# Sums of squares of q and k as two single-pass products, with low parts from GpSimd and a later prompt-bias load

**Trace summary.** The page is one execution under the profiler, slowest core; times in us unless marked ns, Lnnn a source line. Parts: engine busy times, 40 slices in busy tenths (PEclk is TensorE's granted clock), DMA queues, the critical chain, the costliest instruction groups (busy, mean ns, idle before and its releaser), DMA issues.

```text
span 3184.8 us, 49149 instructions
## 1 busy us (share of the span) xinstructions
PE 3109.1 (98%) x18878; PEld 2790.1 (88%) x18878; DVE 2304.3 (72%) x3553; ACT 1907.5 (60%) x3127; POOL 185.2 (6%) x191
## 2 busy tenths in 40 slices
PE   6999999996999999999999999999999999999998
PEld 5777766775999999999999999999999999999997
DVE  6789848457777777677777777777777777777775
ACT  6244478444666666666566666566666666665664
POOL 0000000001010101010101011010101010101000
PEclk9999999997999999999999999999999999999999
DMA  9321266436575757475757666665757574757562
GB/s 345 125 77 56 87 209 223 146 113 265 212 260 200 280 199 291 185 284 217 272 223 257 227 246 251 245 245 217 256 208 284 199 276 185 293 208 283 214 245 96
DMA packets 140940, 692.77 MB, mean 218 GB/s; under 512 B 11040, under 2 KB 48432, under 8 KB 116912
## 3 DMA queue, kind: packets, MB, share of 16 engines
q1 hardware_dynamic: 131680, 663.55, 55.9%
q0 software_dynamic: 8128, 25.17, 3.2%
q10 hardware_dynamic: 912, 1.00, 0.2%
HBM read 650.35 MB, written 39.34 MB: 217 GB/s over the span
## 4 chain that ended last, share of the span: by engine, by line
PE 76%; DVE 1%; DMA 0%; issue 0%; POOL 0%; POOLq 0%; DVEq 0%
PE psG L1855 34%; PE psG L1857 16%; PE psY L1874 5%; PE psY L1877 5%; PE psY L1875 5%; PE psY L1876 5%; PE psY L1878 5%; DMA xg<-xhat_d,isel 0%; DVE idxu L1349 0%; DVE affT L1352 0%; DVE vals L1346 0%; DVE xst L2174 0%; PE psG L1831 0%; POOL out L1920 0%; DVE yp L2122 0%
## 5 line engine op out<-in xcount | busy, mean ns | idle before, releaser
L1855 PE MATMUL psG<-xe,w_gu_hi_part 128*128 128x384 f32 x5632 | 1619.6, 358 | 2.7 <-DVE xe L2184 2.7
L1857 PE MATMUL psG<-xe,w_gu_lo_part 128*128 128x192 f32 x5632 | 1411.4, 251 | 0.0
L1857 PEld LDWEIGHTS psG<-xe,w_gu_lo_part 128*128 128x128 f32 x5632 | 1076.1, 191 | 13.1
L1855 PEld LDWEIGHTS psG<-xe,w_gu_hi_part 128*128 128x128 f32 x5632 | 1058.5, 188 | 16.5 <-DVE xe L2184 3.1
L2097 DVE TENSOR_TENSOR w_gu_lo_part<-raw_gu,w_gu_hi_part 128x1024 fp32r<-128x1024 f32 x704 | 859.9, 1224 | 119.3 <-ACT w_gu_hi_part L1979 119.3
L1979 ACT ACTIVATE w_gu_hi_part<-raw_gu 128x1024 fp32r<-128x1024 f32 x704 | 739.4, 1053 | 13.5 <-DMA raw_gu<-in_w_gu 13.5
L2007 ACT ACTIVATE low<-psG 128x384 f32<-128x384 f32 x352 | 172.8, 491 | 693.9 <-PE psG L1857 693.8
L2132 DVE TENSOR_TENSOR gu<-psG,low 128x384 f32<-128x384 f32 x352 | 195.9, 557 | 495.1 <-ACT low L2007 495.1
L2102 DVE TENSOR_TENSOR w_dn_lo_part<-raw_dn,w_dn_hi_part 128x1024 fp32r<-128x1024 f32 x352 | 431.0, 1224 | 1.5 <-ACT w_dn_hi_part L1990 1.2
L1990 ACT ACTIVATE w_dn_hi_part<-raw_dn 128x1024 fp32r<-128x1024 f32 x352 | 368.0, 1046 | 3.6 <-PE psY L1878 3.6
L1874 PE MATMUL psY<-w_dn_hi_part,hs 128*128 128x512 f32 x704 | 282.6, 401 | 0.0
(11 more groups left out here) (222 smaller groups left out, 3013.9 us busy)
## 6 DMA issues: line engine op xcount, KB each, us to landing
raw_gu<-in_w_gu SPq DMA_DIRECT2D x176, 2048.0 KB, 7.9
raw_dn<-in_w_down SPq DMA_DIRECT2D x176, 1024.0 KB, 8.9
shared<-in_ada_w SPq DMA_DIRECT2D x8, 2048.0 KB, 8.7
w_raw<-in_w_in SPq DMA_DIRECT2D x20, 512.0 KB, 5.5
bias<-in_bias SPq DMA_DIRECT2D x6, 1536.0 KB, 14.7
shared<-in_ada_pairs SPq DMA_DIRECT2D x4, 2048.0 KB, 16.7
qk_d<-shared SPq DMA_DIRECT2D x8, 768.0 KB, 3.8
qk<-qk_d SPq DMA_DIRECT2D x8, 768.0 KB, 7.8
```

What stands on the lines that cost most here:

```text
L1855: pe.matmul(bank[:, 0:2 * CAP], wh, xe[:, k, :, :].rearrange("p a b -> p (a b)"), start=(k == 0), stop=False, skip_group_check=True)
L1857: mm = pe.matmul(bank[:, 0:CAP], wl, xe[:, k, 0, :], start=False, stop=(k == KD - 1), skip_group_check=True)
```

**Old kernel.**

| what | value |
|---|---|
| time, median of 3 runs (lowest to highest) | 3187.05 us (3186.65 to 3187.09) |
| profiled execution: its own time; span of its trace | 3186.61 us; 3184.8 us |
| TensorE busy, whole span | 3109.1 us (98%) |
| 120 to 200 us: TensorE / VectorE / ScalarE busy | 80.00 / 67.49 / 29.61 us |
| 200 to 280 us: TensorE / VectorE / ScalarE busy | 80.00 / 72.90 / 37.52 us |
| 280 to 360 us: TensorE / VectorE / ScalarE busy | 80.00 / 74.14 / 30.87 us |
| GpSimd busy, 120 to 520 us | 0.24 us |
| granted TensorE clock, 120 to 420 us | 1.00 of full |
| store of the last k tile issued by SyncE (L499) | 441.00 us |
| TensorE's last work of `front`; first scores of attention (L1203) | 442.96 us; 445.43 us |

**Task.**

```python
h = rms_norm(x, norm1_g) * (1 + scale1) + shift1
z = h @ w_in
q, k, v, ca, cg = jnp.split(z, [...], axis=-1)
q = rms_norm(q.reshape(B, L, N_ATTN_HEADS, HEAD_DIM), q_norm_g)   # mean of squares over 64 channels
k = rms_norm(k.reshape(B, L, N_ATTN_HEADS, HEAD_DIM), k_norm_g)
attn_out = neighbourhood_attention(q, k, v, rpb)                  # rpb gives the bias tables
conv_out = conformer_conv(ca, cg, conv_w, conv_b, conv_ln_g, conv_ln_b)
x = x + gate1 * (jnp.concatenate([attn_out, conv_out], axis=-1) @ w_out)
h2 = rms_norm(x, norm2_g) * (1 + scale2) + shift2
x = x + gate2 * expert_choice_ffn(h2, w_router, w_gate, w_up, w_down)
```

**Change tried.** The squares of a q or k tile are made twice by ScalarE from the same PSUM tile: once rounded to fp32r (`sq_hi`) and once in float32 (`sqz`). GpSimd subtracts one from the other in chunks of 512 tokens (`sq_lo`, fp32r). Each sum becomes two accumulating fp32r matmuls with `ones_r`, a rounded copy of `ones64` made once, and waits for its chunk of `sq_lo` where it waited for ScalarE's scaled copy. The new tiles lie in space that was free or held finished data; the two loads of `bias_p` (384 KB each) are issued by SyncE behind the last sum of squares, ahead of the first loads of v, and no longer with `bias_s`. The numbers of loads and their sizes are the same.

```diff
+        with ExitStack() as c0:
+            sq_hi = sb(c0, "sq_hi", [P, TOKENS], F32R)
...
+        with ExitStack() as c0:
+            sq_lo = sb(c0, "sq_lo", [P, 2, TOKENS], F32R)
...
+        ones_r = sb(c, "ones_r", [P, P], F32R)
@@ sync: steps of the loop
                     if s == LAST + 1:
+                        sp.wait_ge(side_done, index[("ss", Z_TILES.index(("k", 3)), NCH - 1)] + 1)
+                        for h in range(2):
+                            sp.dma_start(bias_p[:, h], A["bias"][h][:, :, 0:ROW_SETS[1][5]]).then_inc(bias_first, 16)
                         for j in range(2):
                             wait_store(sp, "v", Z_TILES.index(("v", j)))
...
                         for h in range(2):
-                            sp.dma_start(bias_p[:, h], A["bias"][h][:, :, 0:ROW_SETS[1][5]]).then_inc(bias_first, 16)
                             sp.dma_start(bias_s[:, h], A["bias"][h][:, :, ROW_SETS[1][5]:BIAS_COLS]).then_inc(bias_first, 16)
@@ tensor: side jobs
                     elif kind == "ss":
-                        pe.wait_ge(z_act, sum(acts[:j + 1]))
-                        mm = pe.matmul(bank, ones64[:, :], sqz[:, j % 2, chunk(n)], start=True, stop=True)
+                        pe.wait_ge(sq_lo_ready, NCH * qk_before(j) + n + 1)
+                        pe.matmul(bank, ones_r[:, :], sq_hi[:, chunk(n)], start=True, stop=False)
+                        mm = pe.matmul(bank, ones_r[:, :], sq_lo[:, j % 2, chunk(n)], start=False, stop=True)
@@ scalar: evacuation of a tile
                     elif kind in "qk":
-                        act.activation(sqz[:, s % 2, :], prods, ACT.Square)
+                        if qk_before(s) == 0:
+                            act.wait_ge(ada_row, MODS + ROWS)
+                            act.activation(ones_r[:, :], ones64[:, :], ACT.Copy)
+                        act.activation(sq_hi[:, :], prods, ACT.Square)
+                        act.activation(sqz[:, s % 2, :], prods, ACT.Square).then_inc(sq_ready, 1)
                         wait_row(act, s)
@@ gpsimd
+                for j, (kind, _) in enumerate(Z_TILES):
+                    if kind in "qk":
+                        pool.wait_ge(sq_ready, qk_before(j) + 1)
+                        for n in range(NCH):
+                            pool.tensor_tensor(sq_lo[:, j % 2, chunk(n)], sqz[:, j % 2, chunk(n)],
+                                               sq_hi[:, chunk(n)].bitcast(F32), ALU.subtract).then_inc(sq_lo_ready, 1)
```

More of the change, by code:

```diff
@@ L273, in front @@
     qk_r, qk_out, v_out = sem("qk_rstd"), sem("qk_out"), sem("v_out")
+    sq_ready, sq_lo_ready = sem("square_ready"), sem("square_lo")
     stored = [sem(f"z_stored{i}") for i in range(3)]
@@ L283, in gated_by, with qk_before @@
         return sum(dves[:Z_TILES.index(("value", j)) + 1])
+    def qk_before(j):
+        return sum(1 for kind, _ in Z_TILES[:j] if kind in "qk")
     s_act = [1 if job[0] in ("var", "ss") else 0 for _, job in flat]
@@ L834, in _ @@
                         if kind == "ss":
-                            before = sum(1 for k, _ in Z_TILES[:j] if k in "qk")
+                            before = qk_before(j)
                             if before:
```

**After the run.** The edit hardly moved the run time (+0.21%).

The changed kernel takes 3192.78 us (median of 16 runs, 3191.42 to 3195.79) where the kernel before takes 3186.20 us (16 runs): 1.0021 of it, 95% interval 1.0014 to 1.0027. It is slower by 6.6 us. The forecast was 3.8 us faster, 3183.2 us, with a chance of 0.50 for a change within 0.2%, 0.36 for faster and 0.14 for slower; the measured time lies 0.2 us inside the upper end of the stated range (3193 us), on the border between "within 0.2%" and "slower".

A forecast was written before the change was run, and what follows sets the result against it. TensorE, busy without a gap from 120 to 420 us, was taken to bound the stage. 9.6 us saved, less 4.5 us of stalls and 1.3 us for loads, gave 3.8 us less: 3183 us, 3177 to 3193 us in 8 of 10 cases.

The forecast's parts named there:

- The saving: TensorE, sums of q and k tiles: two single-pass products (0.46 us) replace a float32 sum (0.86 us); 24 x 0.40 = 9.6 us less.
- The stalls: TensorE's sums wait for GpSimd chunks held up by VectorE taps: near 8 us over about three tiles, counted as 4.5 us.
- The second square: ScalarE, q and k tiles: an added square of 1.46 us, for which ScalarE has room; no cost in the sum.
- The moved loads: End of the stage: prompt biases land near 447.5 us, where VectorE's first work stood at 446.25 us; 1.3 us more.
- The strongest way to slower: Taps hold GpSimd off until a whole run of them ends; four tiles stall some 6 us each, time about 3203 us.

**Why the prediction was wrong.**

The forecast was 3183.2 us, 3.8 us faster, from 9.6 us saved, 4.5 us of stalls and 1.3 us for the moved loads; the kernel took 3192.78 us, 6.6 us slower. That lies just inside the stated range (up to 3193 us), on the other side of the time before.

**Main cause.** The changed kernel is slower because GpSimd's subtractions and VectorE's taps, which both read SBUF, wait for each other. With GpSimd writing a constant for as long (1.33 us a chunk) in place of subtracting, all else but the operand of the second product kept, the kernel took 3183.83 us: 1.90 us under its runs of the kernel before (ratio 0.9983 to 1.0002), where the changed kernel is 6.58 us above its own (1.0014 to 1.0027). In the traces the projection's stalls were 13.3 us with the subtraction and 5.5 us with the fill: 7.8 us for the exclusion.

**The saving** was forecast as 0.40 us for each of 24 sums, 9.6 us. It held: every sum that did not wait moved the projection ahead by 0.40 to 0.41 us.

**The stalls** were the term that failed: forecast 4.5 us, measured 13.3 us. The prediction had the mechanism: the two engines exclude each other, the second chunk of tile q1 comes near 252 us behind taps that lie back to back, 2.7 us of stall in each of three tiles, 8 us in all. Then it counted half, because no row showed the exclusion, and wrote 4.5 us, where half of 8 is 4. The trace has the second chunk done at 251.84 us and a stall of 2.7 us there, and four tiles whose sums come late, not three: k0 1.9, q1 2.7, k1 2.2, q2 2.0 us, 8.8 us in all. Halving a cost that either stands or does not stand described neither case. The Trainium skill, SBUF — State Buffer, "Who interferes with whom", says that a VectorE instruction with two SBUF inputs contends with a GpSimd instruction that reads SBUF and not with one that only writes it. This case agrees on both halves: subtractions grew from 1.27 to up to 2.85 us beside taps, and eight taps from 14.92 to 17.75 us; fills and the taps beside them did not change (3.98 us for three, 1850 ns).

**What the exclusion does to VectorE** was left out of the sum. Three subtractions put 2.8 us on a run of eight taps and lengthened the norm products, so the last convolution tile was late and TensorE's mean of it waited: the projection fell back by 1.3 us at 397 us, and by nothing with the fill.

**The second square** was said to cost nothing, as ScalarE "has room". Its busy share, 30 to 38 of 80 us, is an average; at a step's edge its operations stand in one queue. Without the second square a kernel whose subtractions were cut from 512 columns to one went from 3181.58 to 3178.11 us, 3.5 us less. In the changed kernel it is seen at the last key tile: the logarithm that frees the PSUM bank of the third sum came 1.5 us later, and that sum's wait rose from 0.4 to 2.8 us.

**The moved loads** were forecast at 1.3 us. VectorE's first scores in attention fell back by 1.28 us more than the projection had, and with the loads moved alone by 1.6 us; size and path were right, with a second path that was not seen: SyncE spends 1.88 us on issuing the two loads, and TensorE's first scores, which start 0.5 us after SyncE's last issue of the stage, came 1.1 us later. What it costs the run is not shown: with the loads moved alone the time (1.0002, 0.9993 to 1.0012) does not tell it apart from none, and the 0.5 us left at the end of that trace are what remains after two stretches of half clock that were each 3.4 us shorter than in the kernel before.

**The strongest way to slower** was that GpSimd is held off until a whole run of taps ends, some 6 us a tile. It did not come: the two engines took turns, one subtraction (up to 2.85 us) to one tap (up to 2.88 us).

**The sum, set right.** The projection saved 9.7 us and lost 13.3 us to stalls. A fill in place of the subtraction took 7.8 us of these stalls away, a subtraction of one column in place of the fill another 0.9 us, leaving out the second square another 3.7 us, and 0.9 us were left. In the two middle kernels some 0.6 us of the stalls is a stretch of half clock that the changed kernel does not have; without it the steps are about 8.4, 0.9, 3.0 and 0.9 us, an estimate from their waits and shifts. With 1.3 us for the loads the changed kernel is 4.8 us behind at the first scores; 0.7 us of that came back by the end of the run, which leaves the 4.2 us of the traced run (4.8 us of span less 0.65 us from before the first sum). The medians differ by 6.6 us; the remaining 1.8 us were not traced.

**What to carry over.**

Before work is put on an idle GpSimd, look at what VectorE does in the same microseconds: where, as here, operations with two SBUF operands lie back to back, each GpSimd operation that reads SBUF waits for one of them and delays the next, and a deadline of a few microseconds is missed although both busy shares are low. A cost that depends on a yes-or-no mechanism is priced in full in one case and left out in the other, with a chance for each, not at half. An engine's room is read at the place in its queue, not from its busy share. And when two variants are compared by when the same matmul starts, the granted clock of each is looked at first: here a stretch at half clock made the stalls with the fill some 0.6 us longer, and shorter ones hid what the moved loads cost.

**What was not expected of the hardware.**

Even a subtraction of one column waits for the tap that is running: of three, two took 1.41 and 1.80 us beside taps, where all three took 0.47 us beside an idle VectorE. With both engines ready all the time, they alternated one to one; neither was kept out for long. TensorE's clock fell to half at the end of a wait of 2.60 us with the fill, and stayed full behind one of 2.78 us at the same place in the changed kernel; why is open. And a wait can bear the wrong name: the 2.07 us before the second sum of q1 is put down to ScalarE, which ended 0.15 us after GpSimd; by the program the sum waits for GpSimd alone there.
